# Strassen's scheme for nine of eleven gate and up pairs in the feed-forwards of a two-layer encoder

### What is the reference?

```python
D_MODEL, SEQ, D_FF = 1024, 512, 2816
def rmsnorm(x, g):
    y = x * lax.rsqrt(jnp.mean(x * x, axis=-1, keepdims=True) + RMS_EPS)
    return y * g
def swiglu(x, wg, wu, wd):
    return (jax.nn.silu(x @ wg) * (x @ wu)) @ wd
for l in range(DEPTH):
    x = x + 0.5 * swiglu(rmsnorm(x, ffn1_norm[l]), ffn1_wg[l], ffn1_wu[l], ffn1_wd[l])
    x = x + mixer(rmsnorm(x, mix_norm[l]))
    x = x + 0.5 * swiglu(rmsnorm(x, ffn2_norm[l]), ffn2_wg[l], ffn2_wu[l], ffn2_wd[l])
```

### What was edited?

A weight unit is cut into four blocks of 512 x 128 (A11 to A22) and x into four of 512 x 256. Seven products of 12 matmuls, each 256 wide, take the place of 48 matmuls that are 512 wide. GpSimd forms the four sums of weight blocks of each unit, ScalarE and VectorE split the seven left operands into high and low parts, ScalarE copies three partial sums from PSUM, and VectorE adds them to the others. The right operands are made once in each feed-forward, from an x that VectorE normalises first (`xn`) in the middle of pair 0; pairs 0 and 1 are worked as before. The low part of the activation is no longer made pair by pair, but unit by unit in the down stage. The core of the diff:

```diff
+NS = 2
+RP = PAIRS - NS
+HALF = SEQ // 2
+S1, S2, S3, S4 = range(4)
+A11, A12, A21, A22 = range(4, 8)
+B11, B21, B22 = range(4, 7)
+STEPS = ((0, A11, B11), (0, A12, B21), (0, S2, S2), (0, S3, S3), (0, S1, S1), (0, S4, B22), (1, A11, B11),
+         (0, A22, S4), (1, S2, S2), (1, A12, B21), (1, S1, S1), (1, S3, S3), (1, S4, B22), (1, A22, S4))
+N_STEP = len(STEPS)
...
+        a32 = sb("a32", [P, NF, SEQ], F32, ffn_mem)
+        tmh = sb("tmh", [P, 4, 4, HALF], F32R, ffn_mem)
+        tml = sb("tml", [P, 4, 4, HALF], F32R, ffn_mem)
         tg = sb("tg", [P, 2, SEQ], F32, ffn_mem)
         sg = sb("sg", [P, 2, SEQ], F32, ffn_mem)
+        mc = sb("mc", [P, 2, 3, HALF], F32, ffn_mem)
+        sum_mem = ExitStack()
+        ws = sb("ws", [P, 4, SEQ], F32, sum_mem)
+        sum_mem.close()
+        ash = sb("ash", [P, 2, SEQ], F32R, ffn_mem)
+        asl = sb("asl", [P, 2, SEQ], F32R, ffn_mem)
+        xn = a32[:, 14:22, :]
+        tm32 = a32[:, 6:14, :].rearrange("p (t a) (b n) -> p t (a b) n", t=4, b=2)
         ffn_mem.close()
...
-            first = isinstance(p, int)
-            c0, c1 = B, B + 1
-            pe.wait_ge(w_lo, 2 * p + c0 + 1)
...
                 for m in range(2):
-                    block_T(pe, ps[:, m, :], c0, m).then_inc(w_half, 1)
-            pe.wait_ge(w_lo, 2 * p + c1 + 1)
-            if not first:
-                pe.wait_ge(a32_done, 2 * p + 22 * f)
-            for m in range(2):
-                block_T(pe, ps[:, 2 + m, :], c1, m).then_inc(w_half, 1)
...
+        def slot(buf, B, j):
+            q = j % 7
+            half = B % 2 if q < 4 else 1 - B % 2
+            return buf[:, half, (q % 4) * 512:(q % 4 + 1) * 512]
+        def operand(B, j):
+            x_, a, _ = STEPS[j]
+            return ws[:, a, :] if a < A11 else raw[:, (B + x_) % 2, (a - A11) * 512:(a - A11 + 1) * 512]
...
+        def right(b, k):
+            if b < B11:
+                return tmh[:, b, k, :], tml[:, b, k, :]
+            rows, cols = {B11: (k, slice(0, HALF)), B21: (4 + k, slice(0, HALF)), B22: (4 + k, slice(HALF, SEQ))}[b]
+            return xgh[:, rows, cols], xgl[:, rows, cols]
...
+        def prod_pe(pe, f, B, r, j):
+            x_, a, b = STEPS[j]
+            first = isinstance(r, int) and r == 0
+            copies, combs = 6 * RP * f + 6 * r + 3 * x_, 8 * RP * f + 8 * r + 4 * x_
+            if a == A22:
+                pe.wait_ge(w_lo, B + 2 * NS + 2 * r + x_ + 1)
+            elif first and j < 2:
+                pe.wait_ge(s_lo, (7 + 12 * RP) * f + 9 + j)
+            else:
+                pe.wait_ge(s_lo, left_count(f, r, j))
+            if a == A11 and not first:
+                pe.wait_ge(s_comb, combs - 4)
+            if first and j == 0:
+                pe.wait_ge(tg_done, 2 * NS * (f + 1))
+            if first and j == 3:
+                pe.wait_ge(a32_done, 22 * f + 2 * NS)
+            if a == S2:
+                pe.wait_ge(s_copy, copies + 1)
+            if a == S1:
+                pe.wait_ge(s_copy, copies + 2)
+            if a == A22:
+                pe.wait_ge(s_comb, combs + 2)
+            bank = 4 * x_ + {A11: 0, S2: 0, S1: 0, A12: 1, S3: 2, A22: 2, S4: 3}[a]
+            lh, ll = slot(wh, B, j), slot(wl, B, j)
+            for k in range(4):
+                mm = three(ps[:, bank, 0:HALF], lh[:, k * P:(k + 1) * P], ll[:, k * P:(k + 1) * P], *right(b, k),
+                           k == 0 and a in (A11, A12, S3, S4), k == 3, a in (S2, S1, A22))
+            mm.then_inc(*((w_half, 2) if j in (9, 13) else (s_prod, 1)))
+        def prods_pe(pe, f, B, r):
+            for j in range(N_STEP):
+                prod_pe(pe, f, B, r, j)
...
+        def left_hi(act, f, B, r, j):
...
+            else:
+                act.wait_ge(raw_in[c % 2], 16 * r + 16 * (c // 2 + 1))
+            ins = nc.scalar.activation(slot(wh, B, j), operand(B, j), ACT.Copy)
+            ins.then_inc(w_hi if a == A22 else s_hi, 1)
...
+        def left_sums_pool(pool, f, B, r, x_):
+            first = isinstance(r, int) and r == 0
+            c = B + 2 * NS + x_
+            q = [raw[:, c % 2, i * 512:(i + 1) * 512] for i in range(4)]
+            done = (4 + 8 * RP) * f + 4 + 8 * r + 4 * x_
+            pool.wait_ge(raw_in[c % 2], 16 * r + 16 * (c // 2 + 1))
+            for i, (u, v, op) in enumerate(((q[2], q[3], ALU.add), (ws[:, S1, :], q[0], ALU.subtract),
+                                            (q[0], q[2], ALU.subtract), (q[1], ws[:, S2, :], ALU.subtract))):
+                if x_:
+                    pool.wait_ge(s_lo, left_count(f, r, (4, 2, 3, 5)[i]) - (3 if first and i in (1, 2) else 0))
+                elif not first:
+                    pool.wait_ge(s_lo, left_count(f, r - 1, (10, 8, 11, 12)[i]))
+                if i in (1, 3):
+                    pool.wait_ge(s_sum, done + i)
+                nc.gpsimd.tensor_tensor(ws[:, i, :], u, v, op).then_inc(s_sum, 1)
...
+        def comb_dve(dve, f, B, r, x_, i):
+            j = ((1, 4, 5, 7), (9, 11, 12, 13))[x_][i]
+            m, cols = ((0, slice(0, HALF)), (1, slice(HALF, SEQ)), (0, slice(HALF, SEQ)), (1, slice(0, HALF)))[i]
...
+                    dve.wait_ge(silu_done, 22 * f + 2 * NS + 2 * r)
+                dst = tg[:, m, cols]
+            else:
+                dst = a32[:, bass.ds(2 * NS + 2 * r + m, 1), cols]
+            nc.vector.tensor_tensor(dst, ps[:, 4 * x_ + bank, 0:HALF], mc[:, x_, part, :], ALU.add).then_inc(s_comb, 1)
+        def a_dve(dve, f, r, m):
+            dve.wait_ge(s_comb, 8 * RP * f + 8 * r + 7 + m)
+            dve.wait_ge(silu_done, 22 * f + 2 * NS + 2 * r + m + 1)
+            a = a32[:, bass.ds(2 * NS + 2 * r + m, 1), :]
+            nc.vector.tensor_tensor(a, a, sg[:, m, :], ALU.mult).then_inc(a32_done, 1)
...
+        def prods_act(act, f, B, r, r_next):
+            for j in range(N_STEP):
+                if j in (0, 2, 4, 6, 8, 10):
+                    copy_act(act, f, B, r, j)
+                if j == 5:
+                    silu_act(act, f, r, 0)
+                if j == 8:
+                    silu_act(act, f, r, 1)
+                if j + 6 < N_STEP:
+                    left_hi(act, f, B, r, j + 6)
+                elif r_next is not None:
+                    left_hi(act, f, B, r_next, j + 6 - N_STEP)
+        def prods_dve(dve, f, B, r, r_next, c_down=None):
+            for j in range(N_STEP):
+                i = {1: (0, 0), 4: (0, 1), 5: (0, 2), 7: (0, 3), 9: (1, 0), 11: (1, 1), 12: (1, 2), 13: (1, 3)}.get(j)
+                if i is not None:
+                    comb_dve(dve, f, B, r, *i)
+                if j >= 12:
+                    a_dve(dve, f, r, j - 12)
+                if j + 5 < N_STEP:
+                    left_lo(dve, f, B, r, j + 5)
+                elif r_next is not None:
+                    left_lo(dve, f, B, r_next, j + 5 - N_STEP)
+                if j == 11 and r_next is None:
+                    split_lo(dve, c_down)
...
+        def right_pool(pool, f):
+            b = [xn[:, 4 * (i // 2):4 * (i // 2) + 4, HALF * (i % 2):HALF * (i % 2 + 1)] for i in range(4)]
+            done = (4 + 8 * RP) * f
+            for i, (dst, u, v) in enumerate(((0, b[1], b[0]), (2, b[3], b[1]), (1, b[3], tm32[:, 0]), (3, b[2], tm32[:, 1]))):
+                if i < 2:
+                    pool.wait_ge(xn_done, 8 * f + 4 * (i + 1))
+                else:
+                    pool.wait_ge(s_sum, done + 2 * i - 3)
...
+        def down_pe(pe, f, c, i, j=0):
             s = c % 2
-            pe.wait_ge(w_lo, 2 * p + c + 1)
+            pe.wait_ge(w_lo, 2 * j + c + 1)
+            pe.wait_ge(a_lo, 22 * f + 2 * i + 4 * j + 2)
...
-                for b in (4, 5, 6, 7, 0, 1, 2, 3):
+                for b in range(KD):
+                    if i == 0 and k2 == 0 and isinstance(j, int) and b in (0, 4):
+                        pe.wait_ge(s_comb, 8 * RP * (f + 1) - (0 if b else 4))
...
         def ffn_pe(pe, f, B, n):
-            ffn_up_pe(pe, f, B, n, 0)
-            with pe.Fori(1, PAIRS) as p:
+            for p in range(NS):
                 ffn_up_pe(pe, f, B, n, p)
+            prods_pe(pe, f, B, 0)
+            with pe.Fori(1, RP) as r:
+                prods_pe(pe, f, B, r)
             c = B + 2 * PAIRS
-            pe.wait_ge(a_lo, 22 * f + NF - 2)
...
-            with pe.Fori(0, (PAIRS - 3) // 2) as j:
-                for t in range(2):
-                    down_pe(pe, c + 1 + t, j, 4 * j + 2 + 2 * t, ah, al, False)
-            down_pe(pe, c + 9, 0, 18, ah, al, False)
-            down_last_pe(pe, c + 10, 20, ah, al)
...
         def ffn_dve(dve, f, B, n, last):
+            for p in range(NS):
+                split_lo(dve, B + 2 * p + 1)
+                if p == 0:
                     norm_dve(dve, n)
                     dve.wait_ge(rstd, n + 1)
                 for m in range(2):
+                    dve.wait_ge(w_half, 2 * (B + 2 * p) + m + 1)
+                    if p:
+                        dve.wait_ge(a32_done, 22 * f + 2 * p - 1 + m)
```

(158 more changed lines are left out.)

125 lines of the change are left out of this document (71 added, 54 removed).

### Where does the old version spend its time?

How to read it: one execution, slowest core, us unless ns; L and a number is a source line. 1 busy time by engine, 2 the same in 40 slices (tenths; PEclk the granted TensorE clock), 3 DMA queues, 4 the chain that set the end, 5 groups by cost and what they waited for, 6 DMA issues and landing times.

```text
span 2037.0 us, 23173 instructions
## 1 busy us (share of the span) xinstructions
PE 1943.2 (95%) x8888; PEld 1594.2 (78%) x8888; DVE 973.6 (48%) x1026; ACT 704.9 (35%) x932; POOL 348.9 (17%) x290
## 2 busy tenths in 40 slices
PE   6999999997989999999999999999949999999996
PEld 4888888785868888888888888888736888888885
DVE  6334322568779534332254334215887554334223
ACT  4232221436347522222143223214547643222212
POOL 2111100213213211110021111002248421111001
PEclk9999999999989999999999999999969999999998
DMA  4222222222111232222223222222210022222221
GB/s 148 103 89 96 103 103 83 97 83 54 65 60 42 78 108 84 101 103 94 92 83 104 102 103 84 102 103 92 83 62 19 24 83 103 103 93 92 104 103 41
DMA packets 36211, 176.66 MB, mean 87 GB/s; under 512 B 12752, under 2 KB 13136, under 8 KB 15552
## 3 DMA queue, kind: packets, MB, share of 16 engines
q1 hardware_dynamic: 33696, 172.55, 23.9%
q10 hardware_dynamic: 2304, 2.98, 0.4%
q0 software_dynamic: 160, 0.43, 0.1%
HBM read 173.85 MB, written 2.10 MB: 86 GB/s over the span
## 4 chain that ended last, share of the span: by engine, by line
PE 88%; DVE 6%; ACT 3%; issue 2%; POOL 1%; ACTq 0%; DMA 0%; POOLq 0%; DVEq 0%
PE ps L264 29%; PE ps L265 28%; PE ps L266 28%; DVE xgl L309 1%; DVE wl L234 1%; PE ps L1120 1%; DVE small L692 1%; DVE th L1764 1%; ACT wh L230 0%; ACT eA L700 0%; PE ps L875 0%; POOL acc L343 0%; PE ps L669 0%; ACT ra L1617 0%; DVE th L1749 0%
## 5 line engine op out<-in xcount | busy, mean ns | idle before, releaser
L264 PE MATMUL ps<-xgh,wh 128*128 128x512 f32 x1792 | 708.2, 395 | 21.6 <-DVE xgl L309 15.0
L265 PE MATMUL ps<-xgl,wh 128*128 128x512 f32 x1792 | 699.4, 390 | 0.0
L266 PE MATMUL ps<-xgh,wl 128*128 128x512 f32 x1792 | 699.4, 390 | 0.0
L234 DVE TENSOR_TENSOR wl<-raw,wh 128x2048 fp32r<-128x2048 f32 (+1 forms) x157 | 360.5, 2296 | 539.4 <-ACT wh L230 539.4
L230 ACT ACTIVATE wh<-raw 128x2048 fp32r<-128x2048 f32 (+1 forms) x157 | 298.0, 1898 | 378.8 <-PE ps L266 377.4
L264 PEld LDWEIGHTS ps<-xgh,wh 128*128 128x128 f32 x1792 | 337.5, 188 | 98.3 <-issue 20.2
L265 PEld LDWEIGHTS ps<-xgl,wh 128*128 128x128 f32 x1792 | 337.7, 188 | 71.9 <-issue 2.9
L266 PEld LDWEIGHTS ps<-xgh,wl 128*128 128x128 f32 x1792 | 337.3, 188 | 71.0
L264 PE MATMUL ps<-ah,wh 128*128 (+1 forms) x704 | 273.9, 389 | 0.0
L265 PE MATMUL ps<-al,wh 128*128 (+1 forms) x704 | 273.9, 389 | 0.0
L266 PE MATMUL ps<-ah,wl 128*128 (+1 forms) x704 | 273.9, 389 | 0.0
(11 more groups left out here) (241 smaller groups left out, 1558.9 us busy)
## 6 DMA issues: line engine op xcount, KB each, us to landing
raw<-in_units SPq DMA_DIRECT2D x161, 1024.0 KB, 4.7
x<-in_xT ACTq DMA_DIRECT2D x8, 256.0 KB, 5.9
outT<-x SPq DMA_DIRECT2D x8, 256.0 KB, 2.1
relb<-in_rpb SPq DMA_DIRECT2D x64, 24.0 KB, 2.1
cosA<-in_rope_a ACTq DMA_DIRECT2D x1, 256.0 KB, 2.7
sinA<-in_rope_a ACTq DMA_DIRECT2D x1, 256.0 KB, 2.9
cosD<-in_rope_d POOLq DMA_DIRECT2D x1, 192.0 KB, 2.9
sinD<-in_rope_d POOLq DMA_DIRECT2D x1, 192.0 KB, 2.8
```

Of the source, the lines that this page charges most:

```text
L234: nc.vector.tensor_tensor(wl[:, c % 2, 0:n], raw[:, c % 2, 0:n], wh[:, c % 2, 0:n].bitcast(F32), ALU.subtract).then_inc(w_lo, 1)
L264: nc.tensor.matmul(dst, lh, rh, start=first, stop=False)
L265: nc.tensor.matmul(dst, lh, rl, start=False, stop=False)
L266: return nc.tensor.matmul(dst, ll, rh, start=False, stop=last)
```

### How long did it take before?

| | |
|---|---|
| median of 3 runs | 2037.1 us (2036.16 to 2037.15) |
| the profiled execution | 2038.83 us, its span 2037.0 us, granted clock 0.98 |
| busy share of the span | TensorE 95%, VectorE 48%, ScalarE 35%, GpSimd 17% |
| chain that ended last | TensorE 88%, VectorE 6%, ScalarE 3%, issue 2% |
| 60 to 330 us, in the first feed-forward | TensorE busy 270.00 of 270.00 us with 1193 matmuls, VectorE 95.70 us, GpSimd 23.64 us |

### Did it help?

The edit cost 2.4% of the run time.

The kernel became slower: 2086.78 us median (2086.1 to 2087.68, 4 runs) against 2037.12 us of before on the same chip, a ratio of 1.0237 with a 95% interval of 1.0217 to 1.0258. The profiled execution has a span of 2085.3 us, 48.3 us more than before, and a granted clock of 0.967 in place of 0.98.

A forecast was written before the change was run, and what follows sets the result against it. TensorE was taken to set the time in the feed-forwards: 2037 us less 57 for shorter pairs, plus 40 for new stalls and 4 for friction, gives 2024 us, range 2000 to 2058 us.

The forecast's parts named there:

- friction: In the loop of pairs: 4 us allowed for friction, though TensorE should stay just ahead of VectorE.
- The rate of narrow matmuls: In the pairs: half-wide matmuls start 0.12 us apart, so a pair's 168 take 20.2 us, 0.93 of the time.
- The gain of the loop: In the feed-forwards' pairs: narrow matmuls remove about 1.6 us from each of 36 pairs, 57 us in all.
- TensorE would stay just ahead: In the loop: operands made five products early keep TensorE ahead of VectorE's about 19 us of work a pair.
- The three stalls: In each feed-forward: new TensorE waits for pair 1's gate split, right operand's last blocks and first low parts; together about 40 us.
- The second: Ahead of the first product: the right operand's last blocks can be split only after pair 1; some 2.5 us.
- the first stall: Ahead of pair 1's gate: its split queues behind x's normalisation on VectorE; some 5 us in three of four feed-forwards.
- The rival that the forecast named: VectorE and GpSimd hold the loop at 21.9 us a pair, stalls remain whole: about 2085 us; slower had chance 0.3.

### Why was the prediction wrong?

The forecast was 2024 us, faster, from 2000 to 2058 us; 2086.78 us was measured. Of the 62.8 us between them some 29 lie in the loop (53 us of gain forecast after friction, 23.6 measured), 14 in TensorE's waits around it (40 us forecast, 54.2 measured) and 17 in slower matmuls outside the loop, behind those waits, for which the forecast had no term.

**Main cause.** The new seams cost more than the shorter pairs give. The chain of preparation that VectorE and GpSimd must work through before the first product, and the queue of VectorE ahead of the down stage, make TensorE wait three times in each feed-forward, and behind each wait its matmuls start at the lower clock for a while. Over four feed-forwards the seams cost 71.4 us (48.9 ahead of the pairs, 14.6 + 7.9 at the down stage), and the 36 pairs gave 23.6 us. With GpSimd's sums in the loop cut to one column the pairs gave 47.6 us, still less than the seams cost. With the normalisation and most of GpSimd's sums left out and two orders changed, the same products ran in 2014.11 us, below the 2037 us of before.

**The rate of narrow matmuls** was right. The forecast took 0.12 us from start to start and 20.2 us for a pair's 168; without GpSimd's sums each pair but the first took 20.16 us.

**The gain of the loop was mis-sized.** The forecast had 57 us less 4 us of friction. The trace had 23.6 us: in the third feed-forward the first pair took 22.5 us and the others 20.8 to 21.4. The work itself was priced nearly right. The forecast reckoned 19 us of VectorE's work a pair beside GpSimd (its own prices, 14 us and 0.45 us more for each of fourteen splits, come to 20.3 us, no less than TensorE's 20.2), and in the running pairs of that feed-forward, 21.1 us long, VectorE was busy 19.8 us; its splits took 1.16 us on average, 1.53 from the raw weights and 0.88 from the sums, where the forecast had 1.19. What failed is the step behind that: that TensorE would stay just ahead of an engine with so little slack, because operands are made five products early. Twice in each of those pairs it waited for a late addition of VectorE or for a copy of ScalarE queued behind such an addition, and the pair took 0.95 us longer. With GpSimd's sums cut to one column the kernel gained 24.0 us, the splits fell to 0.70 and 0.74 us, and each pair but the first took 20.16 us. The Trainium skill, page "SBUF — State Buffer", section "Who interferes with whom", says that a VectorE instruction with both inputs in SBUF contends with a GpSimd instruction that reads SBUF. The trace agrees: the splits slow, while VectorE's additions with one input in PSUM stay at 0.42 us in the same loop.

**The three stalls were found, and two were undersized.** Forecast were 5 us ahead of pair 1's gate, 2.5 us ahead of the first product and 3.7 us ahead of the down stage, the first in three feed-forwards, 40 us in all. Measured were 6.2 us (and 3.5 in the first feed-forward, where none was forecast), 4.3 and 3.7 us, 54.2 us in all. In the first, the eight normalising operations took 9.6 us where 6 to 8 were reckoned. The second was the largest miss of a single wait: the forecast took it for the last blocks of the right operand alone, but VectorE reached even the first block 4.3 us late. Four splits of sums at 2.04 us and four of left operands stood before it, and VectorE had itself waited 8.1 us for pair 1's gate, which TensorE had begun late after the first stall.

**The stalls were summed as if each stood by itself.** Putting pair 1's split ahead of most of the normalisation removed the first stall and let the second grow from 4.3 to 8 us; the kernel fell only from 2086.8 to 2075.1 us, as VectorE then worked almost without a pause. Up to the first product it is one chain: leaving the normalisation out as well brought the first product from 42.2 to 38.8 us after the norm, and there the order within pair 1 became the limit.

**The lower clock had no term.** Each wait of 3.5 us or more at these seams cost some 1.4 to 3 us in matmuls at half speed behind it, some 20 us in all. When a changed order cut the wait ahead of the down stage to 1.5 us, that loss went with it: the down stage of the third feed-forward took 119.6 us and not 121.0, and the kernel 2069.3 us.

**The rival that the forecast named** gave 2085 us, near the measured time, but with another mechanism: a loop no shorter than before. The running pairs were shorter, about 21.1 us against 21.76. That the number was nearly met is luck: the stalls and the clock took what the loop did not.

How much of the wait ahead of the products could be had back by a better order alone is open: the one attempt to move the sums' splits forward brought the start to 43.6 us, later than the 42.2 us without it.

### What carries over to other kernels?

Seven eighths of the arithmetic in half as wide matmuls was worth 0.93 of the time here and not 0.875, so read the distance of starts at the new width first. A gain of 1.6 us a pair pays for little: set beside it the work that must be done once before the scheme can start, as one chain on its engine and with the durations that it has while its neighbour engine runs. An engine that feeds TensorE and comes out at 94% of a pair has no slack: here that cost 0.95 us a pair, and at 65% (13.2 of 20.16 us, without GpSimd's sums) nothing. And count what TensorE loses behind a new wait, here some 1.4 to 3 us for each of 3.5 us and longer.

### What was not expected of the hardware?

In the change a split of 512 columns with both inputs in SBUF took 1.76 us on average, and 1.79 us at most, where GpSimd worked throughout it, against 0.68 us where GpSimd was idle. GpSimd's sums of the same width took 2.2 us in the stretch ahead of the products, against 1.29 us for its product of that width (`sg<-sg,rB`) while VectorE was idle: both engines were slowed at once. From 1112.4 to 1121.7 us of the third feed-forward they did four splits of 1024 columns and four sums. By the durations alone, and with the product's for a sum, these are 4 x 1.21 + 4 x 1.29 = 10.0 us one after the other, and the stretch is 9.3 us: working side by side saved hardly anything. Also, at these seams the lower clock came with every wait of 3.5 us and longer and with the only one of 2.5 us (ahead of pair 1's gate in the first feed-forward, in the run that moved the activation's low parts forward), and not with those of 1.5 us.
